# Two output projections as row halves of the array, in blocks of 352 tokens

### What does this kernel compute?

```python
def short_conv_mixer(h, prev, w_in, w_dw, w_out):
    ...
    return (b_gate * uc) @ w_out, st      # (1056, 1024) @ (1024, 1024)

def sb_mixer(...):
    ...
    return o @ w_o, k, v                  # (1056, 1024) @ (1024, 1024)

def trunk(...):
    for i in range(DEPTH):
        h = rmsnorm(x, norm_mix[i])
        y, st = short_conv_mixer(...)     # i = 0;  sb_mixer(...) for i = 1
        x = x + y
        h = rmsnorm(x, norm_ffn[i])
        y, st = conv_ffn(h, ...)
        x = x + y
```

### Which lines change?

Each projection is made of 24 blocks, 8 output chunks by 3 token blocks. Each pass of a block is two matmuls, one on partitions 0 to 63 and one on 64 to 127 of weights and activations, into two banks. Four pairs of banks go round. VectorE adds first one half's bank to x and then the other's. ScalarE and the next layer's TensorE work wait on counters of blocks in place of those of tiles.

```diff
+BLOCKS = KC * TJ
+SLOTS = 4
+
+def slot_of(n):
+    return (n + SLOTS - 1) % SLOTS
...
+        def half(n, r):
+            b = 2 * slot_of(n) + r
+            return bank[b // 3][:, b % 3, 0:TW]
...
-            def tiles_of(name, tile0, h_base):
-
-                for k in range(KC):
-                    s = (k + 1) % 2
-                    linear(tile0 + k, (tile0 + k) % SPLIT, s, FREE[name][s] + k // 2,
-                           h_base if k == 0 else None)
+            def in_halves(base, tile0, h_base, name):
+
+                for n in range(BLOCKS):
+                    f, j = n // TJ, n % TJ
+                    ring, tokens = (tile0 + f) % SPLIT, slice(j * TW, (j + 1) * TW)
+                    if j == 0:
+                        pe.wait_ge(w_split, tile0 + f + (RAW + 1))
+                    if n >= SLOTS:
+                        pe.wait_ge(block_taken, base + n - SLOTS + 1)
+                    elif n == 1:
+                        pe.wait_ge(taken[0], FREE[name][0] + 1)
+                    elif n == 2:
+                        pe.wait_ge(taken[1], FREE[name][1] + 1)
+                    for k in range(KC):
+                        if n == 0:
+                            pe.wait_ge(h_ready, h_base + k + 1)
+                        for w, h, p in ((w_hi, h_hi, 0), (w_hi, h_lo, 1), (w_lo, h_hi, 2)):
+                            for r in range(2):
+                                rows = slice(DH * r, DH * r + DH)
+                                mm = nc.tensor.matmul(half(n, r), w[ring][rows, k * P:(k + 1) * P], h[rows, k, tokens],
+                                                      start=k == p == 0, stop=k == KC - 1 and p == 2)
+                            if n % TJ == k == p == 0:
+                                mm.then_inc(w_used, 1)
+                    mm.then_inc(block_full, 1)
...
+            pe.wait_ge(block_taken, B_SC_OUT + BLOCKS)
             ffn(0)
...
                     if nth in (1, 3) and f == KC - 1:
 
-                        s = (k_before + f + 1) % 2
-                        act.wait_ge(full[s], FULL[layer_before][s] + (k_before + f) // 2 + 1)
+                        act.wait_ge(block_full, k_before + BLOCKS)
                         for g in range(KC - 1):
                             high(g)
...
+            def add_halves(f, base):
+                for j in range(TJ):
+                    n, tokens = TJ * f + j, slice(j * TW, (j + 1) * TW)
+                    dve.wait_ge(block_full, base + n + 1)
+                    V.tensor_tensor(x[:, f, tokens], x[:, f, tokens], half(n, 0), ALU.add).then_inc(half_added, 1)
+                    dve.wait_ge(half_added, base + n + 1)
+                    V.tensor_tensor(x[:, f, tokens], x[:, f, tokens], half(n, 1), ALU.add).then_inc(block_taken, 1)
...
-            norm(1, lambda f: add_x(f, "sc_out", f, 0), False)
+            norm(1, lambda f: add_halves(f, B_SC_OUT), False)
...
-            norm(3, lambda f: add_x(f, "wo", f, 0), False)
+            norm(3, lambda f: add_halves(f, B_WO), False)
```

More of the change, by code:

```diff
@@ L76, in _count @@
     phase("sc_in", N_SC_IN // 2, N_SC_IN // 2)
-    phase("sc_out", KC // 2, KC // 2)
+    phase("sc_out", 0, 0)
     phase("norm1", 1, 0)
@@ L81, in _count @@
     phase("qkv", 0, 0)
-    phase("wo", KC // 2, KC // 2)
+    phase("wo", 0, 0)
     phase("norm3", 1, 0)
@@ L133, in second_done @@
     return 2 * sum(WIDE[:s + 1])
+BLOCKS = KC * TJ
+SLOTS = 4
+B_SC_OUT, B_WO = 0, BLOCKS
+def slot_of(n):
+    return (n + SLOTS - 1) % SLOTS
 def pair_count(pair, more=None):
@@ L307, in build @@
         h_ready = sem("h_ready")
+        block_full = sem("block_full")
+        half_added = sem("half_added")
+        block_taken = sem("block_taken")
         smp_full = sem("smp_full")
@@ L543, in _ @@
                 sc_in(i, False)
-            tiles_of("sc_out", T_SC_OUT, H_SC_OUT)
+            in_halves(B_SC_OUT, T_SC_OUT, H_SC_OUT, "sc_out")
+            pe.wait_ge(block_taken, B_SC_OUT + BLOCKS)
             ffn(0)
@@ L735, in _ @@
             pe.wait_ge(s_out, NB // 2 + 1)
-            tiles_of("wo", T_WO, H_WO)
+            in_halves(B_WO, T_WO, H_WO, "wo")
+            pe.wait_ge(block_taken, B_WO + BLOCKS)
             ffn(1)
@@ L759, in ready @@
                         act.wait_ge(x_loaded[f], 16)
+                    elif nth in (1, 3):
+                        act.wait_ge(block_taken, k_before + TJ * (f + 1))
                     else:
@@ L902, in _ @@
             split_mixed(lambda: act.wait_ge(taken[0], FREE["sc_out"][0] + 1))
-            norm(1, "sc_out", 0, False)
+            norm(1, None, B_SC_OUT, False)
             act.preload_act_table(ACT.Silu)
@@ L1014, in _ @@
             split_mixed()
-            norm(3, "wo", 0, False)
+            norm(3, None, B_WO, False)
             act.preload_act_table(ACT.Silu)
```

### What does the profiler show before the change?

The page is one execution under the profiler, slowest core; times in us unless marked ns, Lnnn a source line. Parts: engine busy times, 40 slices in busy tenths (PEclk is TensorE's granted clock), DMA queues, the critical chain, the costliest instruction groups (busy, mean ns, idle before and its releaser), DMA issues.

```text
span 2783.2 us, 40819 instructions
## 1 busy us (share of the span) xinstructions
PE 2639.6 (95%) x16774; PEld 2488.9 (89%) x16774; DVE 1450.6 (52%) x1328; ACT 508.4 (18%) x905; POOL 716.8 (26%) x405
## 2 busy tenths in 40 slices
PE   6999999999999999989999999789999999999995
PEld 6999999999999999977878888549999999999995
DVE  6333445444444444557777777523654444444446
ACT  3000221000000000133444444320210000000012
POOL 3333323222222222222111111002222222222222
PEclk9999999999999999989999999889999999999998
DMA  3111111111111111121111111621111111111111
GB/s 128 51 46 45 39 46 46 46 39 46 47 46 39 46 46 38 53 104 39 40 40 39 40 39 47 214 93 46 44 39 46 47 46 47 46 46 46 46 42 62
DMA packets 58230, 149.28 MB, mean 54 GB/s; under 512 B 5458, under 2 KB 25682, under 8 KB 58066
## 3 DMA queue, kind: packets, MB, share of 16 engines
q1 hardware_dynamic: 49186, 122.42, 13.1%
q10 hardware_dynamic: 8880, 24.29, 2.3%
HBM read 128.91 MB, written 17.78 MB: 53 GB/s over the span
## 4 chain that ended last, share of the span: by engine, by line
PE 87%; DVE 7%; issue 3%; ACT 2%; POOL 1%; DMA 0%; DVEq 0%; ACTq 0%; SPq 0%; POOLq 0%
PE bank L442 26%; PE bank L446 25%; PE bank L445 25%; PE bank L615 3%; PE bank L555 3%; PE bank L588 2%; DVE h_lo L1062 1%; PE bank L712 1%; DVE x L1160 1%; DVE y L1150 1%; PE bank L679 1%; ACT a_hi L744 1%; DVE total L1072 1%; DVE h_lo L1108 1%; PE bank L453 1%
## 5 line engine op out<-in xcount | busy, mean ns | idle before, releaser
L442 PE MATMUL bank<-h_hi,w_hi 128*128 128x352 f32 x3648 | 1199.0, 329 | 55.0 <-DVE h_lo L1062 19.0
L446 PE MATMUL bank<-h_hi,w_lo 128*128 128x352 f32 x3648 | 1179.4, 323 | 1.4 <-issue 1.4
L445 PE MATMUL bank<-h_lo,w_hi 128*128 128x352 f32 x3648 | 1178.1, 323 | 0.0
L442 PEld LDWEIGHTS bank<-h_hi,w_hi 128*128 128x128 f32 x3648 | 691.5, 190 | 73.6 <-issue 54.4
L416 POOL CAST w_hi<-raw 128x1024 fp32r<-128x1024 f32 x196 | 210.7, 1075 | 2004.9 <-PE bank L442 1958.7
L445 PEld LDWEIGHTS bank<-h_lo,w_hi 128*128 128x128 f32 x3648 | 693.9, 190 | 0.0
L446 PEld LDWEIGHTS bank<-h_hi,w_lo 128*128 128x128 f32 x3648 | 691.7, 190 | 0.0
L418 POOL TENSOR_TENSOR w_lo<-raw,w_hi 128x1024 fp32r<-128x1024 f32 x196 | 495.8, 2530 | 15.7
L1160 DVE TENSOR_TENSOR x<-x,bank 128x1056 f32<-128x1056 f32 x192 | 238.8, 1252 | 319.3 <-PE bank L446 319.3
L442 PE MATMUL bank<-a_hi,w_hi 128*128 128x352 f32 x1056 | 343.3, 325 | 8.5 <-DVE x L1160 8.5
L445 PE MATMUL bank<-a_lo,w_hi 128*128 128x352 f32 x1056 | 342.1, 324 | 0.0
(11 more groups left out here) (104 smaller groups left out, 1693.8 us busy)
## 6 DMA issues: line engine op xcount, KB each, us to landing
raw<-weights SPq DMA_DIRECT2D x196, 512.0 KB, 3.2
page_k<-cache_k SPq DMA_DIRECT2D x16, 512.0 KB, 6.8
page_v<-cache_v SPq DMA_DIRECT2D x16, 512.0 KB, 6.4
x_spill<-x ACTq DMA_DIRECT2D x8, 528.0 KB, 5.0
k_out<-k_t ACTq DMA_DIRECT2D x8, 528.0 KB, 2.7
v_out<-v_t ACTq DMA_DIRECT2D x8, 528.0 KB, 2.9
x<-x_spill ACTq DMA_DIRECT2D x8, 528.0 KB, 7.4
y_out<-y_rows ACTq DMA_DIRECT2D x3, 1408.0 KB, 5.2
```

Of the source, the lines that this page charges most:

```text
L442: mm = nc.tensor.matmul(o, w_hi[w][:, c0:c0 + P], hi, start=first, stop=False)
L445: nc.tensor.matmul(o, w_hi[w][:, c0:c0 + P], lo, start=False, stop=False)
L446: return nc.tensor.matmul(o, w_lo[w][:, c0:c0 + P], hi, start=False, stop=last)
```

### How fast was the old version?

| | |
|---|---|
| median of 3 runs | 2790.1 us (2787.91 to 2792.24) |
| profiled execution | 2785.22 us, span 2783.2 us |
| TensorE matmul busy | 2639.6 us (95%) |
| TensorE weight load busy | 2488.9 us (89%) |
| VectorE busy | 1450.6 us (52%) |
| ScalarE busy | 508.4 us (18%) |
| GpSimd busy | 716.8 us (26%) |
| mean granted TensorE clock | 0.977 |

### Did it help?

The kernel needs nearly the same time, 0.48% less.

| | |
|---|---|
| median after | 2777.49 us (2768.98 to 2780.18, 6 runs) |
| median before, same chips | 2789.01 us (2781.94 to 2795.13, 6 runs) |
| ratio | 0.9952, 95% interval 0.9932 to 0.9973 |
| profiled execution after | 2776.84 us, span 2774.8 us |

The kernel became 0.5% faster. The prediction was 2803 us, within 2791 to 2832, so the result lies on the other side and outside the range. The profile after has these totals, and two of the three groups of the new matmuls.

What follows compares the result with a forecast made beforehand. TensorE was taken to set the pace in both projections, hiding gains on the add side. Later ends (10 us) and a slower clock (about 3 us), less some 0.3 us per projection, led to 2803 us, range 2791 to 2832.

Steps and rivals of the forecast that it cites:

- The side: Whole kernel: predicted slower, with chances of 0.75 for slower, 0.14 for same and 0.11 for faster.
- The halves: Both projections: two 64-row matmuls overlap, weight loads do not stand in line, and a pass stays at 0.159 us.
- a pass of 0.147 us: Projections: alternating halves hide the gap between matmuls; 1104 passes save 13 us, time 2787 us or less.
- weight loads that queue up: Projections: weight loads of 128 columns queue at 0.1 us each, and the time goes to 2870 us.
- The start: First block of each projection: 24 passes wait for eight h_lo pieces; end 5 us later, 10 us for both.
- The clock: Block 0 of the projections: TensorE mostly waits, so its clock may fall; about 3 us in all.
- The end: After each projection's last pass: two adds of 352 columns replace one of 1056, giving back some 0.3 us each.
- The sum: Both projections: 10 us for later ends, about 3 us for clock, some 0.3 us each given back; 2803 us.

### Why was the prediction wrong?

**The side.** The forecast was 2803 us, slower; 2777.49 us was measured, faster, at a ratio of 0.9952 (0.9932 to 0.9973). The step that failed is the unspoken one: that everything outside the projections keeps its time, so that the sum of the projections' terms is the sum for the kernel. The first ConvFFN, in which no line was changed, got 19.1 us shorter in the profiled executions.

**The main cause.** The change makes TensorE's program longer by 1152 instructions in each projection. The program comes by DMA in pieces of some 256 instructions, and the ConvFFN's loop is fetched again in each trip. The addition is 4.5 pieces, so that the jump back of the first ConvFFN's loop falls at another place between two fetches. In the old place each of its four jumps stopped TensorE for 3.4 to 4.1 us, and the clock then stayed at half for some 3 us; in the new one it stopped it for 0.72 to 0.77 us. Two kernels show that this, and nothing in the projections, is the gain. The kernel before, with nothing but 128 idle semaphore increments ahead of TensorE's first matmul, which move the loop by half a piece, took 2765.58 us against 2786.13 us (ratio 0.9929, 0.9912 to 0.9945). The changed kernel with the same 128 increments took 2795.16 us (ratio 1.0037, 1.0022 to 1.0051), and its four stalls were there again, 14.5 us in all. A third agrees: blocks of 352 tokens with full-height matmuls, which leave the number of matmuls and weight loads as it was, kept the four stalls (15.3 us) and took 2796.88 us against 2786.81 us.

The Trainium skill, in Runtime: NRT & Kernel Launch, section Instruction fetch mechanics, says that programs are streamed in 16 KiB blocks of 256 instructions and that a jump to a target outside the pages held forces a fetch before execution goes on. The trace agrees: 149 packets were 2.44 MB, and a trip of 864 passes fetched 9 of them. The same section of the Trainium skill puts the pages held at two. For TensorE that does not fit, and the measurement decides: the loop of the first layer's input projection, with 864 weight loads and matmuls or more than three such blocks, was gone through again from 162 to 323 us without a fetch.

How long the stop is depends on when the fetch before it began. In the eight traces (the kernel before, the changed one and six variants) all 16 stalls of 3.4 to 4.4 us have the needed fetch 3.0 to 3.4 us behind an ordinary one, and all 48 of 0.6 to 1.2 us have it about 6.7, 9 or 15 us behind. TensorE went on 2.3 to 3.2 us after that fetch began, in every case; in the long stalls it began 1.0 to 1.6 us after TensorE had run dry, in the short ones 1.4 to 2.0 us before. That the needed fetch queues behind the ordinary one fits all of them, but what holds it back is not shown by itself, and distances between 3.4 and 6.4 us did not occur.

**The halves.** It was forecast that two matmuls of 64 rows overlap and that a pass stays at 0.159 us. That holds: 23 blocks of 24 passes took 87.85 us, 0.159 us a pass, and blocks with full-height matmuls took 121.56 us in the first projection where those with halves took 121.33 us. The Trainium skill, in TensorEngine Tiling (Array Packing), section Tiling Modes, says that different tiles can load weights and multiply in parallel; the trace agrees, with 1152 matmuls more and a busy time of 2639.2 us against 2639.6 us. Neither of the forecast's two other cases came, a pass of 0.147 us or weight loads that queue up. Two of its figures don't follow from the rows. The row of the attention scores has eight matmuls of 512 columns, 4096 in all and not 1792, so it is 0.49 ns a column, against 0.92 ns for the mean's six of 352 (2112 columns); the conclusion is the same. And two weight loads of 0.1 us in place of a pass of 0.159 us would add 45 us over 1104 passes, so about 2848 us and not 2870.

**The start.** It was forecast that the first block, with only 24 passes of work, starves while VectorE makes the eight pieces of h_lo that it needs, 5 us a projection. The measured projections, from the first h_lo to the reciprocal of the norm, took 121.33 and 122.68 us against 115.02 us, so 6.3 and 7.7 us more. With the first three blocks fed together from each chunk they took 115.10 and 115.16 us, and the kernel 2764.35 us against 2786.13 us, where the change alone had 2777.49 us against 2789.01 us. The mechanism was right. The size was right for the first projection and 1.5 us low for the second: with its shares of the clock and of the last adds the forecast had 6.2 us for each.

**The clock.** About 3 us were allowed for both projections. The granted clock was 0.68 in the 16 us around the starved first block, where the kernel before had 1.00, and 0.51 in those of the second projection, where it had 0.83. An estimate from the timelines: the first block's add came 1.35 and 1.42 us after the last h_lo, where three passes would be 0.5 us, and in the second projection the next block took 4.71 us in place of 3.82 us. That is about 0.9 us and 1.8 us, and how much of it is the clock was not measured by itself.

**The end.** It was forecast that two short adds in place of a long one give back 0.3 us behind the last pass. From the start of the last add's first instruction to the first h_lo of the next layer it was 1.21 us in both kernels, so nothing was given back.

**The sum.** The whole cost of the change to the projections, in the changed kernel whose 128 increments bring the stalls back, was 9 us (2795.16 against 2786.13 us), where the forecast had 13 us. In that run's profile the two projections took 12.8 us more, and the other stretches together less than in the kernel before; profiled executions differ by some microseconds outside the projections, and where the rest went was not found.

**The range.** It was drawn around terms of the projections alone. The page of before had a row that bore on the rest, the weight loads' 54.4 us of idling put down to "issue", and nothing in the sum allowed for it to change.

### What carries over to other kernels?

When a change adds or removes instructions ahead of a loop, look at the waits put down to "issue" at the jump of each later loop, before and after, and judge the change only once these have been told from the rest; here they were worth 19 us, with the slow clock behind them, and the change's own effect was 9 us the other way. A lot of idle increments ahead of the first matmul, in the shadow of the first load, is a cheap way to try another place: it took the kernel before from 2786.13 to 2765.58 us. And when tiles are cut finer, the first one still has to hold enough work for the time in which its inputs arrive one by one.

### What had not been expected of the hardware

- The ConvFFN's loop on TensorE, of 864 weight loads and 864 matmuls, is fetched anew in every trip: 9 packets from jump to jump, in both kernels. A loop of 432 weight loads and 432 matmuls, that of the first layer's input projection, was not: from 162 to 323 us there was no fetch at all.
- A stop of 3.5 us at a jump costs more than itself: 3.2 us of matmuls every 0.29 us instead of 0.16 us followed it. Jump to jump it was 144.66 us against 140.38 us, 4.3 us, with a stall only 2.70 us longer (3.42 against 0.72 us at the second jump).
- 128 semaphore increments on TensorE do not fit into a wait of 5.4 us; with them the wait was 16.8 us.
- Profiled executions differ in the stretch of attention and samples, whatever was changed: from the reciprocal of the norm ahead of attention to the first h_lo of the second projection it took 650.07 us in the kernel before (1220.02 to 1870.09) and 639.39 us with the first three blocks together (1204.40 to 1843.79). Why was not looked into, and the medians stand for the kernels.
